# Stick-breaking attention: queries on partitions and a backward running-product scan on VectorE

## What was changed

The stage is rewritten with queries on partitions. A unit is 512 keys (`KEY_BLOCK`), a pair of heads and one tile of 128 queries: 1024 columns per partition, 40 units, blocks again from the last to the first.

- TensorE makes the scores in three passes of F32R (high by high, high by low, low by high), each with the pair's heads on the two row halves of the array, and adds the mask on a diagonal. The queries are used as project_own leaves them (`qs_hi`, `qs_lo`); `load_queries` goes.
- ScalarE takes sigmoid(-z) into `stay` and sigmoid(z) into `a`.
- VectorE runs a scan over `stay` from the last key to the first, one for each head: a running product (the added operand is a zero repeated over the columns) that begins with the carry of the later block, 513 columns with a leading 1. It then multiplies `a` by the shifted result `left`.
- GpSimd copies the last product as the next carry.
- TensorE transposes the eight 128 x 128 pieces of `a`, ScalarE copies them from PSUM, and TensorE multiplies by the values, eight F32 matmuls of 128 columns.

Keys and values come in blocks of four tiles, three in a ring, two of them issued in window_and_states; the eight slices of `w_out` are issued together behind block 3. The constants `stick_const` and `before` go. In local only places in memory change.

```diff
-                sp.wait_ge(qs_lo_done, 2)
-                inputs.load_queries(sp)
                 gates.store(sp)
...
+    units = [(n, a, j) for n in range(KEY_BLOCKS) for a in range(PAIRS) for j in range(OWN - 1, (KEY_BLOCKS - 1 - n) // 2 - 1, -1)]
+    Z_RING, G_RING, A_RING, T_RING = 2, 2, 3, 3
...
+                for n in range(2, KEY_BLOCKS):
+                    if n >= KEY_RING:
+                        sp.wait_ge(z_done, units_through(n - KEY_RING))
+                        sp.wait_ge(out_done, units_through(n - KEY_RING))
+                    inputs.load_block(sp, n)
+                    if n == 3:
+                        for k in range(KC):
+                            sp.dma_start(w_out[:, k, :], A["w_out"][:, k, :]).then_inc(w_out_in, 16)
...
+                def take(u):
...
+                        nc.scalar.activation(stay[u % G_RING][:, :, 0:W], z_ps[:, u % Z_RING], ACT.Sigmoid, scale=-1.0).then_inc(stay_done, 1)
...
+                        nc.scalar.activation(a[u % A_RING][:], z_ps[:, u % Z_RING], ACT.Sigmoid).then_inc(taken, 1)
+                def keep_turned(u):
...
+                    nc.scalar.activation(a_t[u % T_RING][:], t_ps[:], ACT.Copy).then_inc(a_t_done, 1)
+                take(0)
+                take(1)
+                for u in range(UNITS):
+                    keep_turned(u)
+                    take(u + 2)
...
+                        for at, (q_part, k_part) in enumerate(((qs_hi, k_hi), (qs_hi, k_lo), (qs_lo, k_hi))):
+                            for r in range(HALVES):
+                                d = slice(r * HEAD, (r + 1) * HEAD)
+                                mm = nc.tensor.matmul(z_ps[:, u % Z_RING, r, :], q_part[d, m, q], k_part[d, m, :], start=(at == 0), stop=(at == 2))
...
+                scores(0)
+                scores(1)
+                for u in range(UNITS):
+                    turn(u)
+                    scores(u + 2)
+                    if u:
+                        output(u - 1)
+                output(UNITS - 1)
...
+                    for r in range(HALVES):
+                        start = 1.0 if first else carry[:, m, j, r:r + 1]
+                        nc.vector.tensor_tensor_scan(l[:, r, ::-1], s[:, r, ::-1], zero[:].to_broadcast([P, W + 1]), start, ALU.mult, ALU.add).then_inc(scanned, 1)
+                    dve.wait_ge(taken, u + 1)
+                    dve.wait_ge(scanned, HALVES * (u + 1))
+                    nc.vector.tensor_tensor(w[:], w[:], l[:, :, 1:], ALU.mult).then_inc(weighed, 1)
```

More of the change, by code:

```diff
@@ L855, in weight_parts @@
-    def weight_parts(self):
[L857 to L865, removed]
@@ L871, in load_group, with load_block @@
+        self.hidden, self.ident, self.later = (sb(n, [P, P]) for n in ("hidden", "ident", "later"))
+    def weight_parts(self):
+        return [self.k_space[:, k * D_MODEL:(k + 1) * D_MODEL] for k in range(2 * KEY_RING)]
+    def load_block(self, queue, n):
+        block, b = KEY_BLOCKS - 1 - n, n % KEY_RING
         for part in range(2):
-            src = self.A["ks"][part].rearrange("(h d) t -> d h t", d=HEAD)[:, :, toks]
-            queue.dma_start(self.keys[b][part * HEAD:(part + 1) * HEAD, :, :].bitcast(F32), src).then_inc(self.kv_in[b], 16)
@@ L929, in stick @@
-    UNITS = len(units)
[L930 to L935, removed]
+    zs, y, qs_hi, qs_lo = own["zs"], own["y"], own["qs_hi"], own["qs_lo"]
@@ L949, in stick @@
[L949 to L959, removed]
+        keys, values, hidden, ident, const_in, kv_in = inputs.keys, inputs.values, inputs.hidden, inputs.ident, inputs.const_in, inputs.kv_in
@@ L987, in log @@
[L987 to L1010, removed]
-                for s in range(UNITS + 1):
-                    if narrow(s - 1):
-                        high_carry(s - 1)
-                    log(s + 1)
-                    weigh(s - 1)
-                    if not narrow(s - 1):
-                        high_carry(s - 1)
-                    exp(s + 2)
+                act.preload_act_table_set("sigmoid_and_others")
@@ L1142, in _ @@
-                softplus(0)
-                def low_carry(n):
-                    if n in copy_after:
-                        at = copy_after[n]
-                        _, _, pairs = copies[at]
-                        c = units[n][2]
-                        dve.wait_ge(c_hi_done, at + 1)
-                        nc.vector.tensor_tensor(carry[32:HEAD, pairs, c:], c_ps[32:HEAD, pairs, c:], carry[32:HEAD, pairs, c:].bitcast(F32), ALU.subtract).then_inc(c_done, 1)
-                for s in range(UNITS):
-                    if narrow(s - 1):
-                        low_carry(s - 1)
-                    softplus(s + 1)
-                    if not narrow(s - 1):
-                        low_carry(s - 1)
```

273 lines of the change are left out of this document (96 added, 177 removed).

## What the kernel has to compute

```python
z = jnp.einsum('bhqd,bhkd->bhqk', q_blk, kf) * scale
before = key_pos[None, :] < q_pos[:, None]
u = jnp.where(before, jax.nn.log_sigmoid(-z), 0.0)
rem = lax.cumsum(u, axis=3, reverse=True) - u
a = jnp.where(before, jnp.exp(jax.nn.log_sigmoid(z) + rem), 0.0)
out = jnp.einsum('bhqk,bhkd->bhqd', a, vf)
```

## Where the time went without the edit

| | us |
|---|---|
| median of 3 runs | 1111.4 (1110.79 to 1114.34) |
| span of the profiled execution (core 3, the slowest) | 1105.7 |
| spans of the 8 cores | 1087.9 to 1105.7 |
| VectorE busy over the span | 594.9 (54%) |
| ScalarE busy | 453.2 (41%) |
| TensorE busy, matmuls | 1005.2 (91%) |

### Profiler output for the unedited kernel

How to read it: one execution, slowest core, us unless ns; L and a number is a source line. 1 busy time by engine, 2 the same in 40 slices (tenths; PEclk the granted TensorE clock), 3 DMA queues, 4 the chain that set the end, 5 groups by cost and what they waited for, 6 DMA issues and landing times. The chain is left out here.

```text
span 1105.7 us, 15200 instructions; the slowest of 8 cores (1087.9 to 1105.7 us)
## 1 busy us (share of the span) xinstructions
PE 1005.2 (91%) x6136; PEld 846.1 (77%) x6136; DVE 594.9 (54%) x959; ACT 453.2 (41%) x782; POOL 104.1 (9%) x128
## 2 busy tenths in 40 slices
PE   1779999999999999998999994799999999976977
PEld 1779999999999999998888894687655444435755
DVE  5556556666666655542563204657765666554521
ACT  3423433434333333332435211157766666662220
POOL 0000000000000000000000002123222222211000
PEclk9899999999999999999889996999999999996989
DMA  3522322232222332232224717936321150005110
GB/s 109 181 77 97 124 80 82 96 101 102 84 97 78 124 104 97 96 106 96 87 91 139 190 59 256 227 85 180 97 76 29 29 102 1 1 13 90 45 49 39
DMA packets 60453, 105.38 MB, mean 95 GB/s; under 512 B 9632, under 2 KB 45344, under 8 KB 57824
## 3 DMA queue, kind: packets, MB, share of 16 engines
q1 hardware_dynamic: 60384, 104.42, 31.2%
HBM read 69.73 MB, written 29.16 MB: 89 GB/s over the span
## 5 line engine op out<-in xcount | busy, mean ns | idle before, releaser
L347 PE MATMUL a_chan_ps<-a_h_hi,a_wc_hi 128*128 128x256 f32 x640 | 186.3, 291 | 11.1 <-DVE a_h_lo L141 8.5
L348 PE MATMUL a_chan_ps<-a_h_lo,a_wc_hi 128*128 128x256 f32 x640 | 182.0, 284 | 0.0
L349 PE MATMUL a_chan_ps<-a_h_hi,a_wc_lo 128*128 128x256 f32 x640 | 181.8, 284 | 0.0
L361 PE MATMUL a_tok_ps<-a_wt_hi,a_h_hi 128*128 128x264 f32 (+1 forms) x512 | 160.1, 313 | 7.4 <-DVE a_wt_lo L383 7.3
L362 PE MATMUL a_tok_ps<-a_wt_lo,a_h_hi 128*128 128x264 f32 (+1 forms) x512 | 159.2, 311 | 0.0
L363 PE MATMUL a_tok_ps<-a_wt_hi,a_h_lo 128*128 128x264 f32 (+1 forms) x512 | 159.1, 311 | 0.0
L347 PEld LDWEIGHTS a_chan_ps<-a_h_hi,a_wc_hi 128*128 128x128 f32 x640 | 123.7, 193 | 12.5 <-DVE a_h_lo L141 9.2
L348 PEld LDWEIGHTS a_chan_ps<-a_h_lo,a_wc_hi 128*128 128x128 f32 x640 | 123.8, 193 | 0.4
L349 PEld LDWEIGHTS a_chan_ps<-a_h_hi,a_wc_lo 128*128 128x128 f32 x640 | 123.6, 193 | 0.0
L361 PEld LDWEIGHTS a_tok_ps<-a_wt_hi,a_h_hi 128*128 128x128 f32 x512 | 97.1, 190 | 8.1 <-DVE a_wt_lo L383 7.8
L1129 DVE SCALAR_TENSOR_TENSOR s_e<-s_e,s_z_ps 128x512 f32<-128x512 f32 (+1 forms) x88 | 56.2, 639 | 79.0 <-ACT s_e L991 78.1
(11 more groups left out here) (254 smaller groups left out, 1816.2 us busy)
## 6 DMA issues: line engine op xcount, KB each, us to landing
a_xt<-in_x_view SPq DMA_DIRECT2D x16, 1024.0 KB, 4.9
tok<-a_tok SPq DMA_DIRECT2D x16, 652.0 KB, 3.0
b_w_raw<-in_w_own SPq DMA_DIRECT2D x20, 512.0 KB, 3.5
i_k_space<-ks SPq DMA_DIRECT2D x32, 256.0 KB, 4.3
km<-a_km_tok SPq DMA_DIRECT2D x16, 384.0 KB, 2.7
r_v<-tok SPq DMA_DIRECT2D x3, 1552.0 KB, 15.7
r_km<-km SPq DMA_DIRECT2D x3, 1536.0 KB, 9.6
ks<-a_ks_hi SPq DMA_DIRECT2D x16, 256.0 KB, 2.6
```

What stands on the lines that cost most here:

```text
L347: nc.tensor.matmul(out, wc_hi[:, i, k, :], hi[:, k, :], start=(k == 0), stop=False)
L348: nc.tensor.matmul(out, wc_hi[:, i, k, :], lo[:, k, :], start=False, stop=False)
L349: mm = nc.tensor.matmul(out, wc_lo[:, i, k, :], hi[:, k, :], start=False, stop=(k == KC - 1))
L361: nc.tensor.matmul(out, hi[:, k, t], wt_hi[half][:, k, :], start=(k == 0), stop=False)
```

## On the chip

New time over old: 0.9069, so faster.

The changed kernel takes 1010.0 us (median of three runs, 1003.9 to 1012.8) beside 1111.4 for the kernel before on the same chip. The ratio is 0.9069, with a 95% interval of 0.9042 to 0.9097. The profiled execution took 1010.0 us with a span of 1008.2 on core 5, against a forecast of 1007 and a span of 1001.9. The total hides two misses of opposite sign: the rewritten stage ended 5.4 us earlier than forecast, and the stage behind it was 11.7 us longer on the slowest core.

What follows compares the result with a forecast made beforehand. Bound by the old stage's ring of hand-offs, then VectorE: 720 + 144 + 3 + 3 + 2 + 4.8 = 876.8 against 980.6, so span 1001.9; with 5.7 us to the median, 1007 us. Range 990 to 1042, about 0.82.

Steps and rivals of the forecast that it cites:

- What bounds the kernel: Rewritten stage, 265 us before: a ring of hand-offs with too little work in flight and no engine full.
- VectorE's unit: Rewritten stage: two scans of 1.22 us and a product of 1.225 us make 3.58 us, bounds 2.8 and 3.9.
- the sum: End of the rewritten stage: 720 + 144 + 3 + 3 + 2 + 4.8 = 876.8 us, against 980.6 before.
- rival 2: A scan's extra cost is fixed: VectorE needs 2.8 us a unit, time 983 to 995 us; chance 0.08.
- TensorE: Rewritten stage: transposes, scores, output and mode changes take 2.9 us a unit with paired row halves, 3.6 in series.
- Rival 1: Rewritten stage: the ring of hand-offs sets a period between 3.95 and 4.8 us, time 1022 to 1056; chance 0.21.
- Rivals 3 and 4: TensorE at 1.2 GHz through most of the stage: 1080 to 1111 us, chance 0.06; with serial row halves 1136 us, 0.03.
- The additions: Rewritten stage, beyond 40 units: 3 us for diagonal units, 3 for low clock, 2 for a key-load stall.
- The first scan: Start of the rewritten stage on VectorE: forecast near 720 us, after scores at half clock and a sigmoid.
- the tail: End of the rewritten stage: transposes 1.2, copy 1.05, output 1.3 and last product 1.25, together 4.8 us.
- The step that failed: Behind the last product, the local stage: its length was to stay within 2 us of the old one.

## Looking back

### Why the prediction came out as it did

*What bounds the kernel.* The old stage was a ring with no engine full, and the new one is set by VectorE: busy 116.3 of 120 us, and half a product less took its own 0.53 us off a unit that didn't wait, 16 of the 21 us forecast off the stage.

*VectorE's unit* was forecast at 3.58 and rounded to 3.6; it is 3.70. The product is as priced. The scan is 1.27 and not 1.22; the run with the constant start shows 1.21, so the slope between the old rows was right and the carried start is what it lacked. The gap between the last scan and the product is 0.10 where 0.03 was taken. 40 units make 4 us more than the sum's 144.

*A scan's fixed excess* (rival 2) is excluded: over the 0.16 us that the prediction took as fixed, the addition has 0.53 and the scan 1.05, twice as much. The rule of the Trainium skill that the prediction cited for it ("DVE: opcode table, instruction layouts, handler registers and perf-mode slots", section 6: the scan at half throughput) agrees with that factor.

*TensorE* was forecast at 2.9 with the heads' row halves together; its floor is 2.94. Rival 1 is excluded by the waits: after the first scan, VectorE on core 5 waited for the sigmoid in two early units only, 0.9 us together, and in the steady unit shown the sigmoid was 0.5 us early. Rivals 3 and 4 needed a low clock through the stage; it was 1.00 except from about 722 to 729 us, with transposes in 1.02 of each 3.70 us.

*The additions* were too large. Diagonals, low clock and the output weights' burst were given 3 + 3 + 2 us; the stretch of 149.4 us is 148.0 for 40 units and 1.4 for all three. The burst stalled no unit ahead of block 4, but only at this pace: with shorter units, unit 12 came 3 to 6 us late on five cores of the run with the plain addition, and later in the version without the product. The first scan came 2.6 us earlier than forecast, and the tail took 4.6 for 4.8. Together: -2.6 + 4.0 - 6.6 - 0.2 = -5.4, which is the difference in the stage's end (871.4 for 876.8).

*The step that failed* is the last one, that the stage behind the last product would keep its length within 2 us. It lasted 136.8 us on the slowest core, 11.7 more than the 125.1 that the sum carried over. The sum took the length of one core in one execution as a constant, and it is none: it is about 2 us longer for each us by which the two cores of a pair come closer, in the old kernel too. Of the 4.8 us between the mean of the seven profiled executions of the new order with this load in place (127.2) and the two of the old (122.4), a gap of 9.3 in place of 10.8 us goes with 2.7 by that slope; the rest is not explained. Whether the change itself shortens the gap stays open: most of it is there when the stage begins. On the pair that set the time it was 7.9 us at the first scans and 4.8 at the end, as core 4 lost 3 us to a pause of TensorE near the thirtieth unit. So the 1007 came near the measured time by luck: 5.4 us too many in the stage and 11.7 too few behind it, with 3.9 less around the span of that execution, nearly cancel.

### What to carry to other kernels

A stage that is a ring of hand-offs gains most when the new order leaves one engine full; its time is then the number of units times that engine's unit, and stalls hardly add to it as long as the unit is long enough to hide them. Before a later stage's length is carried over as a constant, look at all cores and at what it waits for first: here it was a load issued only when the stage began, and issuing it earlier was worth 9 to 13 us, and 8.6 in the kernel before. When one engine is full, look for algebra that takes a whole pass from it.

### What the runs showed of the hardware

- A running product over 513 columns took 1.21 us and a plain addition of the same columns 0.69; a start value read from a column added 0.06 us.
- Matmuls on the two row halves of the array ran side by side also when all of one half stood ahead of the other's in the program (six in 0.97 us instead of 1.44).
- A load into 127 partitions ran at 25 GB/s with a DMA share of 0.06 to 0.07; cut into 112 and 15 partitions it left waits of at most 8.8 us on the slowest core where they had been 25.
- Cores 0 and 1, 2 and 3, 4 and 5, 6 and 7 go together: the local stage took 119 us where the two came 12.5 us apart, 135 at 4.8 and 143 at 1.0, and other pairings show no such line (correlation -0.27 against -0.91). That they slow one another's loads is the likely reading, and not shown.
